# First loads of a one-layer decoder step: activations in two halves on one queue, first weights in one transfer on another

### What is the reference?

```python
def rmsnorm(x, g):
    xf = x.astype(jnp.float32)
    inv = lax.rsqrt(jnp.mean(xf * xf, axis=-1, keepdims=True) + EPS)
    return (xf * inv).astype(x.dtype) * g

def layer(x, ...):                      # D_MODEL 1024, DEPTH 1, float32
    h = rmsnorm(x, g_mix)
    z = h @ w_in                        # u, q, k, v and the branch gates
    u, q, k, v, gl = jnp.split(z, SPLITS, axis=-1)
    ...                                 # pooling mixer, attention, gates, w_out
    f, conv_state = conv_ffn(x, conv_prefix, g_ffn, w_up, conv_w, conv_b, w_down)
    x = x + f
```

### Which lines change?

x goes in two halves on ScalarE's queue, with the vectors between them; pair 0 goes in one transfer on SyncE's queue; SyncE issues pair 1 only when the first half of x has landed. TensorE waits once for the whole of pair 0, ScalarE and VectorE for the halves of x.

```diff
+X_FIRST = 4
...
-        x_in = [sem(f"x_in{n}") for n in range(4)]
-        w_first = [sem(f"w_first{n}") for n in range(4)]
+        x_in = [sem(f"x_in{n}") for n in range(2)]
+        w_first = sem("w_first")
...
-            for n in range(4):
-                sp.dma_start(xT[:, 2 * n:2 * n + 2, :], x[:, 2 * n:2 * n + 2, :]).then_inc(x_in[n], 16)
-                sp.dma_start(ring[:, 0, 4 * n:4 * n + 4, :], first[:, 4 * n:4 * n + 4, :]).then_inc(w_first[n], 16)
+            sp.dma_start(ring[:, 0, :, :], first).then_inc(w_first, 16)
+            sp.wait_ge(x_in[0], 16)
             for i in range(1, PAIRS):
...
                 if pair == 0:
-                    if n % 4 == 0:
-                        pe.wait_ge(w_first[n // 4], 16)
+                    if n == 0:
+                        pe.wait_ge(w_first, 16)
...
         def _(a):
+            a.dma_start(xT[:, 0:X_FIRST, :], x[:, 0:X_FIRST, :]).then_inc(x_in[0], 16)
             a.dma_start(vec[:, :], vectors).then_inc(vec_in, 16)
+            a.dma_start(xT[:, X_FIRST:KD, :], x[:, X_FIRST:KD, :]).then_inc(x_in[1], 16)
             for n in range(4):
                 rows = slice(2 * n, 2 * n + 2)
-                a.wait_ge(x_in[n], 16)
+                if n == 0:
+                    a.wait_ge(x_in[0], 16)
+                elif 2 * n == X_FIRST:
+                    a.wait_ge(x_in[1], 16)
                 a.activation(sqx[:, rows, :], xT[:, rows, :], ACT.Square).then_inc(x_sq, 1)
...
             for k in range(KD):
-                if k % 2 == 0:
-                    dve.wait_ge(x_in[k // 2], 16)
+                if k == 0:
+                    dve.wait_ge(x_in[0], 16)
+                elif k == X_FIRST:
+                    dve.wait_ge(x_in[1], 16)
                 dve.tensor_scalar(xg[:, k, :], xT[:, k, :], vec[:, V_GMIX + k:V_GMIX + k + 1], None, ALU.mult)\
                     .then_inc(xg_done, 1)
```

### What did one profiled run look like?

One profiled execution on the slowest core, in us unless ns is written; L12 is line 12 of the kernel. 1 busy time (PEld: TensorE's weight loads), 2 busy tenths in 40 slices (PEclk: granted clock), 3 DMA queues, 4 the chain that ended last, 5 costly groups with the idle time before them and its releaser, 6 DMA issues.

```text
span 239.6 us, 4367 instructions; the slowest of 8 cores (237.0 to 239.6 us)
## 1 busy us (share of the span) xinstructions
PE 225.5 (94%) x1818; PEld 219.4 (92%) x1818; DVE 86.6 (36%) x274; ACT 56.0 (23%) x136; POOL 30.7 (13%) x73
## 2 busy tenths in 40 slices
PE   6769999999999999999999999999999999999960
PEld 5649999999799999999999999999999999999950
DVE  1424259615020432112645546455464611010021
ACT  3242006510011001242623324233242431010010
POOL 0004301970000002440000000000000202112100
PEclk9799999999999999999999999999999999999995
DMA  6999999999999999999999999999999940000002
GB/s 137 222 318 307 316 318 240 313 311 349 309 319 321 336 324 334 342 328 339 336 334 339 327 339 328 321 297 291 289 275 278 268 167 0 3 0 3 0 0 94
DMA packets 10675, 60.34 MB, mean 252 GB/s; under 512 B 1504, under 2 KB 2416, under 8 KB 3872
## 3 DMA queue, kind: packets, MB, share of 16 engines
q1 hardware_dynamic: 10080, 58.91, 78.4%
q0 software_dynamic: 288, 0.84, 1.3%
q10 hardware_dynamic: 288, 0.32, 0.4%
HBM read 58.66 MB, written 1.40 MB: 251 GB/s over the span
## 4 chain that ended last, share of the span: by engine, by line
PE 85%; DMA 5%; DVE 4%; ACT 3%; SPq 1%; issue 0%; DVEq 0%
PE PS L319 63%; PE PS L474 17%; DMA xT<-x 5%; ACT prob L512 2%; PE PS L370 1%; PE PS L424 1%; PE PS L397 1%; SPq L263 1%; ACT L518 1%; SPq L262 1%; DVE big L639 0%; DVE prob L632 0%; DVE yg L754 0%; PE PS L409 0%; PE PS L339 0%
## 5 line engine op out<-in xcount | busy, mean ns | idle before, releaser
L319 PE MATMUL PS<-h2g,ring 128*128 128x138 f32 x704 | 83.4, 280 | 0.0
L319 PEld LDWEIGHTS PS<-h2g,ring 128*128 128x128 f32 x704 | 83.2, 189 | 0.0
L474 PE MATMUL PS<-act,ring 128*128 128x138 f32 x352 | 41.7, 280 | 0.0
L474 PEld LDWEIGHTS PS<-act,ring 128*128 128x128 f32 x352 | 41.6, 190 | 0.0
L535 ACT ACTIVATE conv<-ext,vec 128x138 f32<-128x138 f32 x44 | 19.7, 494 | 52.1 <-DVE ext L717 52.1
L319 PEld LDWEIGHTS PS<-hn,ring 128*128 128x128 f32 x256 | 30.6, 189 | 1.3 <-issue 0.8
L319 PE MATMUL PS<-hn,ring 128*128 128x138 f32 x256 | 31.5, 281 | 0.2 <-ACT gates L518 0.2
L729 DVE SCALAR_TENSOR_TENSOR conv<-ext,vec,conv 128x138 f32<-128x138 f32 x88 | 27.7, 357 | 0.8
L716 DVE TENSOR_TENSOR ext<-PS,inv 128x138 f32<-128x138 f32 x22 | 6.6, 302 | 33.4 <-PE PS L319 33.3
L319 PE MATMUL PS<-xg,ring 128*128 128x138 f32 (+1 forms) x128 | 17.0, 289 | 0.1
L319 PEld LDWEIGHTS PS<-xg,ring 128*128 128x128 f32 x128 | 16.1, 189 | 1.0 <-issue 0.6
(11 more groups left out here) (133 smaller groups left out, 166.8 us busy)
## 6 DMA issues: line engine op xcount, KB each, us to landing
ring<-weights SPq DMA_DIRECT2D x53, 1024.0 KB, 18.4
xT<-x SPq DMA_DIRECT2D x4, 266.0 KB, 7.1
ring<-weights SPq DMA_DIRECT2D x4, 256.0 KB, 8.2
u<-uext POOLq DMA_DIRECT2D x1, 336.0 KB, 8.0
table<-tables SPq DMA_DIRECT2D x1, 297.0 KB, 13.8
wgrp<-pool_w SPq DMA_DIRECT2D x1, 256.0 KB, 17.0
y<-yg SPq DMA_DIRECT2D x1, 207.0 KB, 2.5
y<-yg ACTq DMA_DIRECT2D x1, 207.0 KB, 4.0
```

Source lines behind the costliest of these rows:

```text
L319: ins = pe.matmul(out, w, row(n), start=n == 0, stop=n == count - 1)
L474: ins = pe.matmul(acc(f"down{m}")[:, 0:OWN], w, act[:, k, :], start=k == 0, stop=k == NFF - 1)
```

### How fast was the old version?

| what | before |
|---|---|
| time, median of 3 (lowest to highest) | 240.33 us (239.65 to 240.54) |
| profiled execution, its own time | 241.39 us |
| its span on the slowest core (core 2) | 239.6 us |
| spans of all cores | 237.0 to 239.6 us |
| mean granted TensorE clock of the cores | 0.972 to 0.996 |
| PE busy on core 2 | 225.5 us (94%) |
| DMA share and rate, 36 to 200 us | 0.96, 305 GB/s |

### What did the forecast say?

TensorE was taken to bound the kernel from the Q stretch on: start 8.8, steps 7.65 and half clock 1.6 put Q at 18.05 instead of 19.16 us, so 240.33 becomes 239.1 us, 8 in 10 between 237.8 and 240.7.

### Did it help?

The kernel now needs 0.77% more time.

| what | before | changed |
|---|---|---|
| time, median of 4 each (lowest to highest) | 240.35 us (239.65 to 240.54) | 242.37 us (242.02 to 242.81) |
| ratio, 95% interval | | 1.0077 (1.0048 to 1.0106) |
| profiled execution, its own time | 241.39 us | 242.81 us |
| its span on the slowest core | 239.6 us (core 2) | 240.9 us (core 6) |
| spans of all cores | 237.0 to 239.6 us | 237.8 to 240.9 us |

The changed kernel is slower, by 2.0 us.

The account below looks back on a forecast made before the run.

Parts of the forecast that it names:

- half clock: TensorE's K and V steps after its initial idle: clock is half for a while, adding some 1.6 us to 7.65 us.
- TensorE bounds the kernel from the Q stretch on: From 19.16 us on the slowest core TensorE is almost gapless; the change is worth only what it moves that start.
- larger transfers move the early bytes faster: Early loads: 171 GB/s in the first 8 us with small transfers, 316 GB/s later with large ones.
- the last part of x leaves the path: Load of x: last quarter in by about 11 us instead of 14.8, so its way to Q ends at 15.4 to 16.5.
- TensorE starts at 8.8 us: First K product waits for whole pair 0: about 1.6 MB must move, start 8 to 10 us, middle 8.8.
- The rates assumed: Early loads ahead of TensorE's start: 200 to 270 GB/s from 2 us on.
- The sum: Start of the Q stretch: 8.8 us, 17 steps of 7.65 us and 1.6 us of half clock give 18.05 us.
- a way to the other side: Early loads: pair 0 lands at 10.5 us, half clock costs 3 us, Q at 21.1, about 242 us; slower by over 0.5%: 0.18.

### Why was the prediction wrong?

**The main cause of the slowdown.** TensorE's first K product needs a tile of x, the vectors and a tile of pair 0. Before, small pieces of them came first, and TensorE started at 6.6 to 9.0 us (median 7.2). In the changed kernel half of x, the vectors and the whole of pair 0 are in flight together on two queues and end almost together, and TensorE starts at 9.9 to 11.3 us (median 11.0). Then come 17 steps one behind the other, the sixteen tiles of K and V and the sum of squares, some of them at half clock, and behind them the Q stretch, the products with Q's weights from pair 1 on. It begins at 20.8 instead of 18.3 us by the medians, and the kernel takes 242.37 instead of 240.35 us. Three runs show that each part of the change is enough to hold the start. With x and pair 0 in quarters again but still on two queues, the first quarter of x was used at 6.5 to 9.4 us instead of 3.8 to 4.9 and the kernel took 241.96 us. With the vectors issued ahead of x besides, it was used at 7.3 to 10.8 us, and one execution took 241.72 us, beside 240.06 us for the kernel before. With the large transfers on one queue, half of x was used at 5.7 to 7.9 us, but the whole pair came at 9.3 to 11.5 us and the kernel took 241.71 us.

**Right in the main: TensorE bounds the kernel from the Q stretch on, and the change is worth what it moves the start of that stretch.** From there to the last inverse root all eight cores of the changed kernel took 212.2 us. With pair 1 issued without its wait, Q began 4.0 us later still, the inverse root was 4.0 us later too, and the time 3.2 us, 245.55 us. What the rule left out shows in the kernel before: its cores with an early Q lost up to 1.5 us more, partly in waits for weights, so that of the 2.4 us 1.7 were left at the inverse root.

**Right: larger transfers move the early bytes faster, and the last part of x leaves the path.** Forecast were "about 11 us instead of 14.8". The second half of x was used at 11.2 to 12.2 us, and the slowest core moved 207 GB/s in the first 8 us where it had moved 171. But it was on the path of some cores only: before, the last quarter was used at 14.7 us on core 2 and at 12.6 to 13.5 on the others, and three cores had no wait between the first K product and Q.

**Wrong, the step that failed: that TensorE starts at 8.8 us because only about 1.6 MB must move ahead of it.** This term of the sum was mis-sized by 2.2 us: it measured 11.0 us. The rates assumed, 200 to 270 GB/s, were right: on core 6 of the changed kernel 257 GB/s on average from 2 us to 9.75 us, when the first half of x was used. The bytes were not. What the two queues had moved by then (q1 is SyncE's, with pair 0, q10 ScalarE's, with x and the vectors; packets, MB, share of the 16 engines' time),

```profile
q10 hardware_dynamic: 390, 1.07, 42.5%
q1 hardware_dynamic: 144, 1.05, 35.9%
```

is 2.12 MB: the whole of pair 0 and 1.07 of the 1.20 MB of x and vectors. In this kernel the first half of x, though ahead in its queue, had no right of way over its follower, nor over the other queue. The forecast gave the second half of x the last place and let it take no share. Pair 0 alone accounts for a part: it landed at 9.0 to 10.5 us, median 10.0, 1.2 us later than forecast. The rest is what TensorE waited for in its place: the vectors, with which VectorE began at 10.6 us by the median, and VectorE's first product, 0.4 us. The Trainium skill, page "DMA: Bandwidth & Descriptors", section "Issuing engines are not separate DMA queues", says that transfers from any issuing engine run on the same 16 engines and interleave, and that issuing from several at once saves only issue time. The trace agrees as to the interleaving: 106.5 KB of vectors took 8.7 us beside 1024 KB of weights that took 8.8 us.

**Missed: the vectors.** The forecast did not speak of their place behind the first half of x. VectorE got them 0.2 to 0.9 us after that half, in the profile of the changed kernel. Moving them ahead alone gained no start, though: 10.9 us against 11.0 by the medians, since the half of x then held VectorE.

**Too small: the half clock.** Forecast were 1.6 us above the 7.65 us of 17 steps at full speed. From the first K product to the Q stretch the cores took 9.3 to 10.7 us, median 10.0, so 2.4 us above. Before, this stretch was even longer (median 10.8 us), but on five of the eight cores it held 1.0 to 2.4 us of waits for data, and slow steps ahead of such a wait cost little or nothing; this is argued from the timelines and was not tried. Now no wait is left in it and every slow step counts. With 20 instead of 8 matmuls on ones ahead, four of the cores ran it at full speed, Q began at 19.5 us and the kernel took 240.63 us (two executions), with the same loads and a start 0.5 us earlier.

**The baseline.** The sum went from Q at 19.16 us on the slowest core to 18.05. What came is 20.1 to 21.9 us, median 20.8. Against the median of the cores before, 18.3 us, the forecast was a gain of 0.3 us and not of 1.1. The prediction named a way to the other side: the pair at 10.5 us because both queues share evenly, 3 us of half clock, Q at 21.1 and about 242 us. Time and Q came out so; a slowdown of over 0.5% had been given 0.18. Its mechanism holds only in part, for the vectors held TensorE and not the pair, and the queues did not share evenly: see below.

**What stays open.** The profiled executions of the two kernels differ by 1.4 us, the medians of four by 2.0, and a Q stretch 2.4 us later lies behind both. The weight waits of the early cores before account for some of the gap, and so does the end behind the last inverse root, which took 7.0 us before and 6.1 after by the medians; why it differs is open. And the runs with quarters on two queues differ from before in the wait of pair 1 too. That this wait does x no harm is argued from the run of the changed kernel without it (245.55 us), and was not tried with quarters. It can harm the weights behind: with all in quarters on two queues the slowest core of the profile was one that began Q early, at 18.06 us, and then waited 2.35 us for weights. So how much of the loss of these runs is x and how much the wait is not shown; the late first use of x is.

### What carries over to other kernels?

Transfers in flight together can end together: what the first instruction needs should be small and alone at the head, the vectors included, and the rest should be issued behind it, not beside it on another queue. Of the kernels here the one before comes closest to this; no run went further. When transfers are merged, ask for each waiting engine which byte it needs first and what all must move until then, not when the last byte lands. And if a bound engine starts later after an idle, count the half clock behind it at full price, because waits that hid it before may be gone.

### What did the hardware show that was not expected?

- The two queues did not share evenly. In the first 7 us of the changed kernel SyncE's queue, with pair 0, moved 2.0 to 2.6 times what ScalarE's moved, with x and the vectors, on every core (0.79 to 1.00 MB against 0.33 to 0.48). Core 6:

```profile
q1 hardware_dynamic: 121, 0.97, 46.4%
q10 hardware_dynamic: 122, 0.48, 30.4%
```

- Both queues moved about as many packets in that time, 121 and 122 on core 6, and those of pair 0 were twice as large, 8.0 KB against 3.9 by the mean. No run varied the size of the packets alone.
- A place at the head helped on one queue and little on two. 532 KB of x at the head of the one queue that also carried pair 0 were used at 5.7 to 7.9 us, at the head of a queue beside it at 9.1 to 10.7. And a small follower could be late: in the kernel with x in halves and pair 0 in quarters, VectorE on core 7 got the vectors at 10.37 us and ScalarE the half of x at 7.21, although the vectors were issued directly behind it and are a fifth of its size. The Trainium skill, page "DMA: Bandwidth & Descriptors", section "Queues, rings and completion order", says that each of the 16 engines takes turns between the queues that have work, a packet at a time. That fits the equal numbers of packets above. The section also says that completion is not first in, first out for an issuing engine; no run here shows that: the vectors landed behind the half of x.
- The half clock did not come on all cores after 3 us of idle: with 20 matmuls ahead, four of eight cores kept full speed through all 17 steps, core 3 among them after 3.11 us idle, while core 1 fell to half after 2.75 us.
- The granted clock of a window is not always the speed of the steps. Core 6 of the changed kernel shows 1.00 in the windows from 10 to 16 us, while its steps there took 0.89 us; core 0 shows 0.62 from 12 to 16 us with the same steps. The durations are the safer sign.
